# A hybrid encoder on one core: the attention weights of one head turned by VectorE blocks and a trip through DRAM instead of by TensorE

## The chip, the cores and the metric

The kernel runs on one NeuronCore of a Trainium2 chip. TensorE multiplies matrices, VectorE and ScalarE work elementwise, GpSimd (POOL) splits weights here, SyncE (SP) issues the loads. Each engine works through its own list in order and waits on semaphores. The metric is the device time of one execution in microseconds (us), as the median of several runs.

## The reference

Two pre-norm residual layers over 512 tokens of width 1024. Each layer projects the normed input and runs three token mixers side by side: A, a gated linear attention; B, a differential softmax attention of 4 heads; C, a dilated-window softmax attention of 8 heads of 64 channels. Each is gated with a SiLU path, the three are projected, merged by sigmoid gates and projected again. All inputs are float32. For the third branch, whose three window patterns amount to one softmax over keys with a log-count mask:

```
s = einsum('qd,kd->qk', qc, kc) * hd ** -0.5 + log_count_mask
p = exp(s - max(s)) ; w = p / sum(p)
o_c = w @ vc ; y_c = o_c * silu(c_g)
```

## The kernel before, in words

Channels lie on partitions and tokens along the free dimension, except for the attention weights: a tile of them has 128 queries on partitions and 512 keys along the free dimension. To multiply them with the values, the keys must come to the partitions, so each tile is turned, 128x128 piece by piece.

A layer runs four groups (a Python call for the first, a hardware loop for the other three). A group computes one head of A, one of B and two of C (head 0 and 1 of the group). Its projections are matmuls of weights that were split into a high part `wh` and a low part `wl` by GpSimd (L410 to L427), three matmuls for each of eight pieces. Seven of these projection tiles (`cg`, `m0` to `m5`, 56 steps of three matmuls) are fillers: TensorE does a few steps of them wherever the attention would make it wait (`fill`, L1175).

A group has twelve tiles of attention weights, u = 0 to 11: u = 0 to 3 are B's four blocks of 128 queries, u = 4 to 11 are C's, with block (u - 4) // 2 and head (u - 4) % 2. `scores(p)` on TensorE (L1239) makes two score tiles, j = 2p and 2p + 1. VectorE takes each row's maximum (`row_max`, L940; for C it adds the mask and keeps the negated scores in `sneg`), ScalarE the exponential with its sum (`exp`, L708), VectorE divides into `w[:, u % 2]` (`weights`, L972), TensorE turns it by four transposes into a bank `turn[u % 2]` (`turn_weights`, L1258), and ScalarE copies the bank to `wt` or `wt1` (`turned`, L716). The products with the values (`values`, L1266) come at the end of the group, both heads together.

Between these, ScalarE makes the norm factors of A and B (L752 to L759): two Ln and one Exp, with table loads, right after the merge gate of `m2`. `scores(p)` for p above 4 waits for the maxima up to 2p - 1 (`max_ready`). SP (L360) loads the weight tiles in one list, each as soon as GpSimd has split the tile that lay in its place; the last three loads of a group's loop belong to the next group.

Of the kernel before, what the change touches and what calls it, by code (L numbers as in the profile page):

```python
# [22 lines left out]
P = 128  # L23
DEPTH, S, D = 2, 512, 1024
KT = D // P
QB = S // P
# [34 lines left out]
BRANCH_TILE, OUT_TILE = 1 + NG * NT, 1 + NG * NT + 24  # L61
FILLERS = ["cg", "m0", "m1", "m2", "m3", "m4", "m5"]
# [76 lines left out]

def unit_of(j):  # L140

    return j // 2 if j < 8 else j - 4


def build(nc, x_d, w_d, par_d, up_d, gain_d, cos_d, sin_d, lmask_d, cmask_d, gmask_d, ident_d, out_d, gate_d, xkeep_d):
    with ExitStack() as ctx:
# [97 lines left out]
        turn_done = sig("turn_done", 12)  # L244
# [20 lines left out]
        wt_ready = sig("wt_ready", 12, 1)  # L265
# [24 lines left out]
        w_ready = sig("w_ready", 12)  # L290
# [3 lines left out]
        dve_grp = sig("dve_grp", 35)  # L294
# [15 lines left out]

        swapped = sig("swapped", 2 * 64)
# [41 lines left out]

        def apart(eng):


            eng.sem_inc(s_passed.sem, 1)

        @block.sync
        def _(sp):  # L360
# [4 lines left out]
            def unit(L, row, slot):  # L365
                sp.dma_start(raw_w[:, slot, :, :], w_d[L * ROWS_LAYER + row, :, :].rearrange(
                    "p (t c) -> p t c", c=P)).then_inc(loaded[slot].sem, 16)

            for L in range(DEPTH):
# [12 lines left out]
                with sp.Fori(0, NG) as i:  # L382
                    sp.wait_ge(*soft_ready.at(L * NG + i, 0))
                    sp.dma_start(up[:, :], up_d[L * NG + i, :, :]).then_inc(s_up.sem, 16)
                    for j in range(GU):
# [3 lines left out]
                        unit(L, i * GU + (4 + j), arrival(4 + j)[0])  # L389
                for row in range(BRANCH_ROW + RAW, ROWS_LAYER):  # L390
# [123 lines left out]
        def _(act):  # L514
# [40 lines left out]
            for L in range(DEPTH):  # L555
# [15 lines left out]
                def group(i, first):  # L571
# [136 lines left out]
                    def exp(j):  # L708
                        act.wait_ge(*max_ready.at(G, j + 1))
                        if j >= 4:  # L710
                            act.wait_ge(*w_ready.at(G, unit_of(j - 4) + 1))
# [4 lines left out]
                    def turned(u):  # L716
                        act.wait_ge(*turn_done.at(G, u + 1))
                        if u == 4:
                            act.wait_ge(*out_done.at(G, 3))
                        q = (u if u < 4 else (u - 4) // 2) * P  # L720
                        act.activation((wt if u < 4 or u % 2 == 0 else wt1)[:, :, q:q + P], turn[u % 2][:, :].rearrange("p (k q) -> p k q", k=QB),  # L721
                                       ACT.Copy).then_inc(wt_ready.sem, 1)

# [70 lines left out]
        def _(dve):  # L794
# [30 lines left out]
            for L in range(DEPTH):  # L825
# [45 lines left out]
                def group(i, first):  # L871
# [68 lines left out]
                    def row_max(j):  # L940
# [3 lines left out]
                        else:  # L944
                            b = (j - 8) // 2
# [26 lines left out]
                    def weights(u):  # L972
                        if u >= 2:
                            dve.wait_ge(*turn_done.at(G, u - 1))
# [16 lines left out]

                    dve.wait_ge(*b_parts.at(G, 1))
# [481 lines left out]
```

## Time and profile before

| | us |
|---|---|
| median of 3 runs (lowest, highest) | 1239.95 (1239.26, 1241.86) |
| the profiled execution, its own time | 1237.68 |
| its span, first to last instruction | 1235.9 |
| TensorE busy | 1210.9 (98%) |
| VectorE busy | 695.7 (56%) |
| ScalarE busy | 441.9 (36%) |
| GpSimd busy | 832.1 (67%) |
| TensorE's mean granted clock | 0.996 of full |

TensorE is nearly always busy, so what counts is how long each of its instructions holds the queue: matmuls are pipelined, and the distance from one start to the next is the cost of one, not the busy time shown for it. For the other engines the rows say what released them after an idle time.

### The profile page before, as it was taken

What the parts mean: (1) busy time and instruction counts of PE and PEld (TensorE: products, weight loads), DVE (VectorE), ACT (ScalarE), POOL (GpSimd) and SP (SyncE); (2) the same over time, 40 slices, a digit from 0 to 9 for tenths busy, and PEclk for the clock granted to TensorE, in tenths of its full rate; (3) what the DMA queues carried; (4) which work ended last, traced back from release to release, by engine and by line L of the source; (5) the groups of instructions that cost most, each with busy time, mean ns of one, the idle gap of its engine ahead of it and who ended that gap; (6) DMA issues with size and microseconds to landing.
All of it is one profiled execution on the core that took longest, in us unless ns stands there. A gap on an engine that the chain in (4) does not pass through costs nothing.

```text
span 1235.9 us, 17632 instructions
## 1 busy us (share of the span) xinstructions
PE 1210.9 (98%) x5840; PEld 984.2 (80%) x5840; DVE 695.7 (56%) x1037; ACT 441.9 (36%) x799; POOL 832.1 (67%) x595
## 2 busy tenths in 40 slices
PE   7999999999999999999999999999999999999995
PEld 5877888788878887787888778887887798777884
DVE  6686327532753385677658841583247335648842
ACT  6425523542454235100253453145324532450012
POOL 5787377638762976677749753885488548757881
PEclk9999999999999999999999999999999999999998
DMA  6333233323332333374244222523252314336611
GB/s 241 103 119 113 94 103 109 106 94 113 100 104 93 119 102 129 125 256 154 90 155 145 86 105 77 170 79 107 73 153 90 116 56 148 102 107 232 204 69 68
DMA packets 52079, 148.62 MB, mean 120 GB/s; under 512 B 6848, under 2 KB 8384, under 8 KB 51648
## 3 DMA queue, kind: packets, MB, share of 16 engines
q1 hardware_dynamic: 29088, 103.04, 24.0%
q10 hardware_dynamic: 22944, 44.98, 12.0%
q8 instruction: 25, 0.41, 0.1%
q14 instruction: 22, 0.18, 0.0%
HBM read 114.45 MB, written 16.78 MB: 106 GB/s over the span
## 4 chain that ended last, share of the span: by engine, by line
PE 93%; DVE 3%; DMA 1%; ACT 1%; ACTq 1%; issue 1%; POOLq 0%; POOL 0%; DVEq 0%
PE proj L1098 53%; PE proj L1202 10%; PE turn L1337 4%; PE turn L1263 3%; PE score L1337 3%; PE score L1255 3%; PE score L1256 2%; PE mbank L1271 2%; PE obank L1271 2%; PE mbank L1337 2%; PE obank L1337 2%; PE proj L1116 1%; PE obank L1290 1%; DMA big<-big 1%; DVE yl L1033 1%; PE mbank L1090 1%
## 5 line engine op out<-in xcount | busy, mean ns | idle before, releaser
L426 POOL TENSOR_TENSOR wl<-raw_w,wh 128x512 fp32r<-128x512 f32 x352 | 503.9, 1452 | 31.7 <-POOL wh L417 31.7
L417 POOL TENSOR_SCALAR wh<-raw_w 128x1024 fp32r<-128x1024 f32 x176 | 215.4, 1224 | 284.6 <-issue 101.9
L1098 PE MATMUL proj<-hh,wh 128*128 128x512 f32 x1024 | 405.6, 396 | 0.5 <-DVE big L1060 0.5
L1098 PE MATMUL proj<-hh,wl 128*128 128x512 f32 x1024 | 400.5, 391 | 0.0
L1098 PE MATMUL proj<-hl,wh 128*128 128x512 f32 x1024 | 399.5, 390 | 0.0
L1098 PEld LDWEIGHTS proj<-hh,wl 128*128 128x128 f32 x1024 | 192.2, 188 | 41.8
L1098 PEld LDWEIGHTS proj<-hh,wh 128*128 128x128 f32 x1024 | 192.4, 188 | 41.0 <-issue 1.3
L1098 PEld LDWEIGHTS proj<-hl,wh 128*128 128x128 f32 x1024 | 192.5, 188 | 39.2
L536 ACT ACTIVATE six<-big 128x512 f32<-128x512 f32 x24 | 15.0, 626 | 202.9 <-DVE big L1060 202.9
L949 DVE CUSTOM_DVE_ANT_0 six<-score,lmask 128x512 f32<-128x512 f32 x64 | 43.2, 684 | 66.3 <-PE score L1256 66.3
L907 DVE TENSOR_TENSOR group<-big,group 128x512 f32<-128x512 f32 x24 | 37.5, 1613 | 71.7 <-ACT big L633 71.4
L721 ACT ACTIVATE big<-turn 128x512 f32<-128x512 f32 x96 | 56.1, 593 | 59.8 <-PE turn L1263 59.0
L713 ACT ACTIVATE six<-score,negmax 128x512 f32<-128x512 f32 x64 | 43.5, 685 | 81.5 <-DVE negmax L943 81.5
L1202 PE MATMUL proj<-wh,hh 128*128 128x384 f32 x192 | 64.8, 337 | 0.0
L1202 PE MATMUL proj<-wh,hl 128*128 128x384 f32 x192 | 64.2, 334 | 0.0
L1202 PE MATMUL proj<-wl,hh 128*128 128x384 f32 x192 | 64.1, 334 | 0.0
L1255 PE MATMUL score<-yh 128*128 128x512 f32 x128 | 56.5, 442 | 3.5 <-DVE group L938 3.5
L351 POOL TENSOR_TENSOR yh<-big,yh 64x1024 fp32r<-64x1024 f32 x16 | 38.3, 2396 | 31.7 <-ACT yh L656 30.3
L713 ACT ACTIVATE six<-six,negmax 128x512 f32<-128x512 f32 x64 | 46.0, 718 | 31.3 <-DVE negmax L949 31.3
L1263 PE MATMUL turn<-ident,w 128*128 128x128 f32 x384 | 56.3, 272 | 0.0
L1263 PEld LDWEIGHTS turn<-ident,w 128*128 128x128 f32 x384 | 46.5, 139 | 10.5
L616 ACT ACTIVATE big<-proj 128x512 f32<-128x512 f32 x32 | 19.2, 599 | 95.4 <-PE proj L1098 95.2
(205 smaller groups left out, 1886.8 us busy)
## 6 DMA issues: line engine op xcount, KB each, us to landing
raw_w<-weights SPq DMA_DIRECT2D x175, 512.0 KB, 3.3
gate_scratch<-gstage ACTq DMA_DIRECT2D x48, 256.0 KB, 2.0
six<-gate_scratch ACTq DMA_DIRECT2D x16, 768.0 KB, 5.4
big<-big ACTq DMA_DIRECT2D x64, 128.0 KB, 4.2
yh<-yh ACTq DMA_DIRECT2D x64, 128.0 KB, 2.4
big<-x_t SPq DMA_DIRECT2D x4, 512.0 KB, 6.6
big<-x_t SPq DMA_DIRECT2D x1, 2048.0 KB, 8.9
x_scratch<-big SPq DMA_DIRECT2D x1, 2048.0 KB, 7.3
```

The lines of the kernel that those rows point to most:

```text
L351: return eng.tensor_tensor(yh[other, q_of(n, head):low_of(n, head) + 1:4, :], t[own, 0:2, :], yh[own, q_of(n, head):high_of(n, head) + 1:2 ...
L417: pool.tensor_scalar(wh[:, slot, :, :], src, 1.0, 1.0, ALU.mult, ALU.mult).then_inc(pool_high.sem, 1)
L426: ins = pool.tensor_tensor(wl[:, slot, half, :], src[:, half, :], wh[:, slot, half, :].bitcast(F32), ALU.subtract)
L713: act.activation(probs[:, j % 4, :], src, ACT.Exp, bias=negmax[:, j:j + 1], scale=k, accum_out=sums[:, j:j + 1]).then_inc(exp_done.sem, 1)
L721: act.activation((wt if u < 4 or u % 2 == 0 else wt1)[:, :, q:q + P], turn[u % 2][:, :].rearrange("p (k q) -> p k q", k=QB), ACT.Copy).the ...
L949: dve.tensor_tensor_reduce(sneg[:, j % 2, :], score[j % 2][:, :], lmask[:, S - P - P * b:2 * S - P - P * b], -1.0, 3.0e38, ALU.add, ALU.mi ...
L1098: last = pe.matmul(dst, a[:, slot, k, :], b[:, k, :], start=(k == 0 and a is wh and b is hh), stop=(k == KT - 1 and a is wl))
L1202: last = pe.matmul(proj[b % 2][:, 0:3 * P], a(k)[:, P * b:P * b + P], c[:, 0:3, k, :], start=(k == 0 and n == 0), stop=(k == KT - 1 and n ...
L1255: pe.matmul(score[head][:, :], yh[:, q_of(n, head), q], yh[:, high_of(n, head), :], start=True, stop=False)
L1263: last = pe.transpose(turn[u % 2][:, P * k:P * k + P], w[:, u % 2, P * k:P * k + P], ident[:, :])
L1271: last = pe.matmul(dst, v[:, k, cols], weights[:, k, :], start=(k == 0), stop=(k == QB - 1))
L1337: last = pe.matmul(zbanks[zt % 6][:, :], a[:, SLOT[c % BRANCH_SLOTS], n, :], (yl if is_low else yh)[:, b, :], start=(k == 0 and a is wh an ...
```

## The change

C's tiles are now ordered by head: u = 4 to 7 are head 0's four query blocks, u = 8 to 11 head 1's. Head 1's are turned by TensorE as before. For head 0's (`VIA`):

- VectorE only inverts the row sum (`inverse`), ScalarE multiplies the exponentials by it in place (`scale`), and VectorE transposes 32x32 blocks within the tile into `w` (`turn_32`). Two tiles, u and u + 1, are interleaved by 32 columns in the two halves of `w`.
- SP then stores the pair to a scratch tensor in DRAM (`send`, four DMAs of 32 partitions each, in pieces of 64 elements) and loads it back into `wt1` with the keys on the partitions (`bring`, four DMAs). The first store stands in SP's list behind the second to last load of the group, the rest at the end of the group's loop.
- `turn_32` of the second pair (u = 6, 7) waits until the first store has landed, the divisions of u = 8 and 9 until the second has.
- The columns of head 0's output come in another order, so the last instruction of the branch becomes four on 64x128 (one per query block) and one on 64x512.

```diff
+VIA = list(range(4,8))
+BY_PE = [u for u in range(12) if u not in VIA]
+PAIRS = len(VIA) // 2
...
+        def w_free(G, u):
+
+            if u in VIA:
+                m = VIA.index(u) // 2
+                return sent.at(G, 64 * m) if m else turn_done.at(G, len([n for n in BY_PE if n < u]))
+            if u - 2 in VIA:
+                return sent.at(G, 64 * (VIA.index(u - 2) // 2 + 1))
+            return turn_done.at(G, BY_PE.index(u - 2) + 1)
...
+            def send(G, m):
+
+                sp.wait_ge(*turned_32.at(G, 2 * m + 2))
+                for a in range(4):
+                    sp.dma_start(turned_d[m, :, :, a, :], w[32 * a:32 * a + 32, :, :].rearrange("i n s -> i (n s)").rearrange(
+                        "i (x j) -> i x j", j=64)).then_inc(sent.sem, 16)
+
+            def bring(G, m):
...
+                sp.wait_ge(*sent.at(G, 64 * (m + 1)))
+                k, q = (0 if u >= 4 else QB), 2 * P * (u % 4 // 2)
+                for c in range(4):
+                    sp.dma_start(big[32 * c:32 * c + 32, k:k + QB, q:q + 2 * P], turned_d[m, :, QB * c:QB * c + QB, :, :].rearrange(
+                        "i x a j -> i x (a j)")).then_inc(back.sem, 16)
...
+                        if j == 15:
+                            send(L * NG + i, 0)
+                    bring(L * NG + i, 0)
+                    send(L * NG + i, 1)
+                    bring(L * NG + i, 1)
...
+                    def scale(u):
+
+                        j = 2 * u if u < 4 else u + 4
+                        act.wait_ge(*rs_ready.at(G, VIA.index(u) + 1))
+                        act.activation(probs[:, j % 4, :], probs[:, j % 4, :], ACT.Copy, scale=rs[:, j:j + 1]).then_inc(scaled.sem, 1)
...
                     for u in range(4, 10):
+                        if u < 8:
+                            scale(u)
                         exp(u + 6)
-                        turned(u)
+                        if u >= 8:
+                            turned(u)
...
-                    weights(4)
+                    inverse(4)
                     row_max(10)
+                    turn_32(4)
...
                     for u in range(5, 12):
-                        weights(u)
+                        if u < 8:
+                            inverse(u)
+                        else:
+                            weights(u)
                         if u < 10:
                             row_max(u + 6)
+                        if u < 8:
+                            turn_32(u)
...
-                    dve.scalar_tensor_tensor(y[:, 2 * NG + i, :], mbank[:, :], 0.5, sg[:, 2, :], ALU.mult, ALU.mult).then_inc(y_read.sem, 1)
+                    h0, h1 = rows_of(0), rows_of(1)
+                    for b in range(QB):
+                        dve.scalar_tensor_tensor(tokens(y[h0, 2 * NG + i, :], b), by_token(mbank[h0, :], b), 0.5, tokens(sg[h0, 2, :], b), ALU.mult, ALU.mult)
+                    dve.scalar_tensor_tensor(y[h1, 2 * NG + i, :], mbank[h1, :], 0.5, sg[h1, 2, :], ALU.mult, ALU.mult).then_inc(y_read.sem, 1)
...
-                        turn_weights(u)
+                        if u >= 8:
+                            turn_weights(u)
...
+                    pe.wait_ge(*back.at(G, PAIRS * 64))
+                    pe.wait_ge(*wt_ready.at(G, len(BY_PE)))
```

On VectorE, before, from the division of u = 6 to that of u = 8 (L988 and L990 are the reciprocal and the division, L949 the row maximum with its mask):

```order
L988 RECIPROCAL rs<-sums 128x1 [waits exp_done,turn_done]
L990 TENSOR_SCALAR w<-six,rs 128x512 [waits dve_grp]
L949 ISA six,negmax<-score,lmask 128x512 [waits score_done,exp_done]
L949 ISA negmax 128x1
L988 RECIPROCAL rs<-sums 128x1 [waits exp_done,turn_done]
L990 TENSOR_SCALAR w<-six,rs 128x512 [waits dve_grp]
L949 ISA six,negmax<-score,lmask 128x512 [waits score_done,exp_done]
L949 ISA negmax 128x1
L988 RECIPROCAL rs<-sums 128x1 [waits exp_done,turn_done]
L990 TENSOR_SCALAR w<-six,rs 128x512 [waits dve_grp]
```

The same place in the changed kernel (L1074 inverts, L1021 is the row maximum, L1086 the 32x32 transpose, L1060 and L1062 reciprocal and division of u = 8):

```order
L1074 RECIPROCAL rs<-sums 128x1 [waits exp_done]
L1021 ISA six,negmax<-score,lmask 128x512 [waits score_done,exp_done]
L1021 ISA negmax 128x1
L1086 STREAM_TRANSPOSE w<-six 128x4x4x32 [waits sent,scaled]
L1074 RECIPROCAL rs<-sums 128x1 [waits exp_done]
L1021 ISA six,negmax<-score,lmask 128x512 [waits score_done,exp_done]
L1021 ISA negmax 128x1
L1086 STREAM_TRANSPOSE w<-six 128x4x4x32 [waits sent,scaled]
L1060 RECIPROCAL rs<-sums 128x1 [waits exp_done,sent]
L1062 TENSOR_SCALAR w<-six,rs 128x512 [waits dve_grp]
```

The maximum of score tile 13, the second one shown, now stands behind a transpose that waits for ScalarE's `scaled` and for the store's `sent`, and the division of u = 8 waits for `sent`.

On ScalarE, before, from the merge gate of m2 (L704, with its store L706) through the norm factors (L755 to L759) to the exponential of tile 12 (L713):

```order
L704 ACTIVATE gstage<-proj 128x512 [waits gstored0]
L705 REGISTER_ALU
L706 ISA [waits act_free]
L706 DMA gate_scratch<-gstage 128x512
L755 ACT_TABLE_LOAD
L755 ACTIVATE group<-mbank,cst 128x512 [waits out_done]
L756 REGISTER_ALU
L757 ACTIVATE group<-obank,cst 128x512 [waits out_done]
L759 ACT_TABLE_LOAD
L759 ACTIVATE group<-group 128x1024 [waits act_grp]
L709 REGISTER_ALU
L713 ACTIVATE six,sums<-six,negmax 128x512 [waits w_ready,max_ready]
```

The end of that place in the changed kernel (L831 is the Exp of the norm factors, L791 `scale`, L776 the exponential):

```order
L831 ACT_TABLE_LOAD
L831 ACTIVATE group<-group 128x1024 [waits act_grp]
L790 REGISTER_ALU
L791 ACTIVATE six<-six,rs 128x512 [waits rs_ready]
L772 REGISTER_ALU
L776 ACTIVATE six,sums<-six,negmax 128x512 [waits turned_32,max_ready]
L791 ACTIVATE six<-six,rs 128x512 [waits rs_ready]
```

The scaling of u = 6 stands right behind the norm factors, the scaling of u = 7 behind the next exponential. On SP the group's loop ended, before, with its last loads:

```order
L366 DMA raw_w<-weights 128x1024
L388 REGISTER_ALU
L366 ISA [waits split_done]
L366 DMA raw_w<-weights 128x1024
L382 REGISTER_ALU
L382 COMPARE_AND_BRANCH
```

In the changed kernel, from the first store (L412) on, with the last load (L405) and the two read-backs (L424):

```order
L412 DMA turn_scratch<-w 512x1x64 [waits turned_32]
L412 DMA turn_scratch<-w 512x1x64 x3
L446 REGISTER_ALU
L405 ISA [waits split_done]
L405 DMA raw_w<-weights 128x1024
L421 ISA [waits c_parts]
L424 DMA big<-turn_scratch 32x4x256 [waits sent]
L424 DMA big<-turn_scratch 32x4x256 x3
L410 REGISTER_ALU
L412 DMA turn_scratch<-w 512x1x64 [waits turned_32]
L412 DMA turn_scratch<-w 512x1x64 x3
```

The last load of the loop, and through the loop's end all loads of the next turn of it, now stand behind waits for VectorE and for the stores.

## Rows read from the trace of the kernel before

**Rows 1.** The page: span, and the chain of waits by engine.
```profile
span 1235.9 us, 17632 instructions
PE 93%; DVE 3%; DMA 1%; ACT 1%; ACTq 1%; issue 1%; POOLq 0%; POOL 0%; DVEq 0%
```
**Rows 2.** Timeline of TensorE, turn of u = 8: start, duration, what.
```profile
251.47 0.60 PE L1263 MATMUL turn<-ident,w 128*128 128x128 f32 x4
251.82 0.48 PE L1098 MATMUL proj<-hh,wh 128*128 128x512 f32 x1
252.14 0.40 PE L1098 MATMUL proj<-hl,wh 128*128 128x512 f32 x1
252.37 0.40 PE L1098 MATMUL proj<-hh,wl 128*128 128x512 f32 x1
```
**Rows 3.** Timeline of TensorE, same group: scores(7), the products with the values.
```profile
247.69 0.48 PE L1255 MATMUL score<-yh 128*128 128x512 f32 x1
...
260.93 3.65 PE L1271 MATMUL mbank<-big,group 128*64 128x512 f32 x16
```
**Rows 4.** Timeline of VectorE, same group, around tile u = 5.
```profile
235.50 0.95 DVE L1011 TENSOR_TENSOR yl<-group,yl 128x512 fp32r<-128x512 f32 x1
236.37 0.74 DVE L1012 SCALAR_TENSOR_TENSOR y<-obank,sc,group 128x512 f32 x1
237.03 0.15 DVE L988 RECIPROCAL rs<-sums 128x1 f32<-128x1 f32 x1
237.21 0.49 DVE L990 TENSOR_SCALAR w<-six,rs 128x512 f32<-128x512 f32 x1
237.61 0.68 DVE L949 CUSTOM_DVE_ANT_0 six<-score,lmask 128x512 f32<-128x512 f32 x1
```
**Rows 5.** Timeline of ScalarE, same group: squares, exp(11), the stretch, exp(12).
```profile
234.72 0.59 ACT L747 ACTIVATE yl<-obank 128x512 fp32r<-128x512 f32 x1
...
238.85 0.72 ACT L713 ACTIVATE six<-six,negmax 128x512 f32<-128x512 f32 x1
...
241.38 0.59 ACT L704 ACTIVATE gstage<-proj 128x512 f32<-128x512 f32 x1
...
247.34 0.71 ACT L713 ACTIVATE six<-six,negmax 128x512 f32<-128x512 f32 x1
```
**Rows 6.** Groups of instructions by shape: busy us, mean ns, idle before and releaser.
```profile
L943 DVE TENSOR_REDUCE negmax<-score 128x1 f32<-128x512 f32 x64 | 41.1, 682 | 12.5 <-PE score L1256 12.2
...
L1055 DVE TENSOR_TENSOR hl<-w,hh 128x512 fp32r<-128x512 f32 x16 | 24.2, 1511 | 0.6
...
L529 ACT ACTIVATE yh<-big,gain 128x512 fp32r<-128x512 f32 x16 | 11.3, 708 | 0.0
...
L966 DVE SCALAR_TENSOR_TENSOR state<-state,decay,turn 64x128 f32<-64x128 f32 x32 | 10.8, 337 | 0.9
```
**Rows 7.** DMA issues: queue, count, KB each, median us to landing.
```profile
raw_w<-weights SPq DMA_DIRECT2D x175, 512.0 KB, 3.3
gate_scratch<-gstage ACTq DMA_DIRECT2D x48, 256.0 KB, 2.0
```
**Rows 8.** DMA queue, 241:244, a gate store: packets, MB, share of 16 engines.
```profile
q10 hardware_dynamic: 144, 0.26, 23.5%
```
**Rows 9.** DMA queue, 238.9:239.8, load of the gate matrix in 516-byte rows.
```profile
q1 hardware_dynamic: 58, 0.02, 10.3%
```
**Rows 10.** Last matmul (timeline); stretches with busy time per engine, PEclk, DMA, GB/s.
```profile
1222.93 1.12 PE L1085 MATMUL mbank<-six,mean 128*128 128x512 f32 x2 [0.59 <-ACT six L536]
...
1226.00:1227.00 1.00, 0.00 (x0) 0.00 (x0) 0.17 (x1) 0.99 (x3) 0.00 (x0) 0.79 0.00 0
1227.00:1228.00 1.00, 0.00 (x0) 0.00 (x0) 1.00 (x2) 0.34 (x1) 0.46 (x1) 0.50 0.00 0
```
**Rows 11.** Timeline of VectorE, behind the group's end.
```profile
266.00 0.29 DVE L876 TENSOR_TENSOR up_low<-up,up_high 128x128 fp32r<-128x128 f32 x1 [0.55 <-DVE y L1023]
```
**Rows 12.** Timeline of TensorE, the next group's gate product, which needs it.
```profile
268.79 0.40 PE L1193 MATMUL turn<-low,up_high 128*128 128x512 f32 x1
```
**Rows 13.** Chain of waits in order of time, end of layer 0: start, us, what.
```profile
506.91 3.87 DVE yl L1033 x7
```

More of the change, by code:

```diff
@@ L137, in low_of, with steps_of_weights, build @@
     return 6 * n + 4 + head
+def steps_of_weights():
+    return sum(2 if u in VIA else 3 for u in range(4)) + sum(1 for u in range(4, 12) if u not in VIA)
 def unit_of(j):
     return j // 2 if j < 8 else j - 4
-def build(nc, x_d, w_d, par_d, up_d, gain_d, cos_d, sin_d, lmask_d, cmask_d, gmask_d, ident_d, out_d, gate_d, xkeep_d):
+def build(nc, x_d, w_d, par_d, up_d, gain_d, cos_d, sin_d, lmask_d, cmask_d, gmask_d, ident_d, out_d, gate_d, xkeep_d, turned_d):
     with ExitStack() as ctx:
@@ L289, in build @@
         max_ready = sig("max_ready", 16)
-        w_ready = sig("w_ready", 12)
+        w_ready = sig("w_ready", len(BY_PE))
+        rs_ready = sig("rs_ready", len(VIA))
+        turned_32 = sig("turned_32", len(VIA))
         y_read = sig("y_read", 3, 1)
@@ L309, in build @@
         pool_high = sig("pool_high", ROWS_LAYER)
+        sent = sig("sent", PAIRS * 64)
+        back = sig("back", PAIRS * 64)
         swapped = sig("swapped", 2 * 64)
@@ L1249, in scores @@
                             pe.wait_ge(*copied[1].at(G, 64))
-                        n, b = p // 4, p % 4
-                        q = slice(P * b, P * b + P)
-                        for head in range(2):
-                            pe.matmul(score[head][:, :], yh[:, q_of(n, head), q], yh[:, high_of(n, head), :], start=True, stop=False)
-                            pe.matmul(score[head][:, :], yh[:, q_of(n, head), q], yh[:, low_of(n, head), :], start=False, stop=True).then_inc(score_done.sem, 1)
+                        n = p // 4
+                        for half in range(2):
+                            head, b = (half, p) if n == 0 else ((p - 4) // 2, 2 * (p % 2) + half)
+                            q = slice(P * b, P * b + P)
+                            pe.matmul(score[half][:, :], yh[:, q_of(n, head), q], yh[:, high_of(n, head), :], start=True, stop=False)
+                            pe.matmul(score[half][:, :], yh[:, q_of(n, head), q], yh[:, low_of(n, head), :], start=False, stop=True).then_inc(score_done.sem, 1)
                     def turn_weights(u):
-                        pe.wait_ge(*w_ready.at(G, u + 1))
-                        if u >= 2:
-                            pe.wait_ge(*wt_ready.at(G, u - 1))
+                        turned = BY_PE.index(u)
+                        pe.wait_ge(*w_ready.at(G, turned + 1))
+                        if turned >= 2:
+                            pe.wait_ge(*wt_ready.at(G, turned - 1))
                         for k in range(QB):
@@ L1264, in turn_weights, with values @@
                         last.then_inc(turn_done.sem, 1)
-                    def values(ready, done, *products):
-                        pe.wait_ge(*wt_ready.at(G, ready))
+                    def values(done, *products):
                         for k in range(QB):
@@ L1300, in group @@
                     fill(3)
-                    values(4, out_done, (obank[:, :], slice(P, 2 * P), wt))
+                    pe.wait_ge(*wt_ready.at(G, 4))
+                    values(out_done, (obank[:, :], slice(P, 2 * P), wt))
                     for u in range(4, 10):
```

63 lines of the change are left out of this document (50 added, 13 removed).

## The prediction

> **What bounds the kernel now.** I read the page first: the span and the chain of waits [rows 1]. 93% of the chain is TensorE, so the kernel is a queue of matmuls with little air in it; a matmul taken away shortens the run by its slot, and a wait put into that queue lengthens it by its whole length, since TensorE works in order. Then I followed one group in its steady state, the second of layer 0, on TensorE, VectorE and ScalarE [rows 2 to 5]; in the chain the eight groups of the two layers repeat the same weights stretch piece by piece. All times below are on the clock of that group. There TensorE never stops between its score products, its filler products and its turns: a turn begins where the filler before it ends.
>
> **What is removed.** One turn is four transposes of 128x128. From its start to the next matmul are 0.35 us, and that matmul holds its place 0.32 us where the one behind it holds it 0.23 [rows 2]: 0.35 + 0.09 = 0.44 us. Four turns go per group, 1.76 us, and there are eight groups: 14.1 us. This is the whole possible gain, 1.1%. The four evictions on ScalarE and four divisions on VectorE that go with them were hidden under the fillers and give nothing by themselves.
>
> **What is added, first wait.** The place is the score product pair scores(7) on TensorE, which began at 247.69 [rows 3]. Four turns earlier in the queue are gone, so it could now begin at 247.69 - 1.76 = 245.93. It needs row_max(13), and on VectorE that now stands behind turn_32(6), the 32x32 transpose of the third tile, which needs scale(6) on ScalarE. In ScalarE's order scale(6) comes right behind the stretch that makes the two norm factors (gate copy, two table loads, two Ln, one Exp); that stretch ran from 241.38 to 247.34, 5.96 us [rows 5]. Before, the division of tile 6 needed nothing of ScalarE that stood behind that stretch. When does the stretch begin now? The squares end at 234.72 + 0.59 = 235.31 [rows 5]; scale(4), an SBUF to SBUF copy with a scale, is priced by the nearest such row at 0.71 [rows 6], to 236.02; the transpose turn_32(4) has no row. Between the plainest VectorE pass over 128x512, 0.49 for the division (start of the reciprocal at 237.03 to the next instruction at 237.61 is 0.58 for both [rows 4]), and a slow pass with two inputs of 1.51 [rows 6], I take 0.68, the row of a pass with one element per cycle [rows 6]: to 236.70. The two instructions on obank take 0.87 and 0.66 by their starts [rows 4], to 238.23; a reciprocal 0.2; row_max(11) 0.69 [rows 4], to 239.1; exp(11) 0.72 [rows 5], to 239.8. Then the stretch, to 245.8; scale(6) to 246.5; turn_32(6) to 247.2; the reciprocal of tile 7 and row_max(13) to 248.1. TensorE waits 248.1 - 245.93 = 2.2 us. The bounds of the transpose move this by -0.4 to +1.7, as two transposes lie in that chain.
>
> **What is added, second wait.** The place is turn_weights(8) on TensorE, 251.47 - 247.69 = 3.78 us behind scores(7) [rows 2, 3], so at 248.1 + 3.78 = 251.9. weights(8) now waits until the second send has landed, because it writes into the tile that the send reads. scale(7) ends at 248.1 (exp(12), the reciprocal, then 0.71), turn_32(7) at 248.8. Then the send: four DMAs on SP, together 512 KB, in pieces of 64 elements, 256 bytes: 2048 pieces, 128 for each of 16 engines. No row shows a store of this grain. Bounds: a weight load of the same 512 KB lands in 3.3 us [rows 7], which is the low end; the high end takes each piece as dear as a 2 KB packet of a gate store, where 144 packets took 23.5% of 16 engines over 3 us [rows 8], 11.3 / 144 = 0.078 us. That store lands in 2.0 [rows 7], of which nine packets per engine are 0.7, so 1.3 is fixed, and the high end is 1.3 + 128 x 0.078 = 11.3 us. Nearest in size are the 516-byte packets of the gate matrix load: 58 packets took 10.3% of 16 engines over 0.9 us [rows 9], 0.026 each, with the engines mostly idle between them. I take 0.033 and so 1.3 + 4.2 = 5.5 us, near that row, with a little for the loads and the first read-back beside it. Then sent at 254.3, the division 0.58 [rows 4], turn_weights(8) at 254.9: a wait of 3.0 us.
>
> The Trainium skill, DMA: Bandwidth & Descriptors, section Specifications, gives 512 bytes as the smallest transfer at line rate and says that smaller ones are done as read-modify-write. By that rule the small piece pays twice; the rows above do not show it, as their small packets are loads into SBUF. What it would do here is the third rival below.
>
> **The clock.** TensorE stood still from the end of its last matmul at 1222.93 + 1.12 = 1224.05; the granted clock was 0.79 on average in 1226 to 1227 and 0.50 after [rows 10], so it fell from 2.4 to 1.2 GHz some 2.5 us after the stop. The second wait is longer than that. No row shows the way back; I take it as long as the fall, 2.5 us at half speed, 1.25 us per group. Bounds: nothing, and all 13 us from there to the end of the group's last products at half speed.
>
> The Trainium skill, TensorE: Matmul & The Clock Gate, section Rules for kernel authors, warns of idle gaps between bursts of matmuls for this reason; the trace agrees, with its 2.5 us.
>
> **What is hidden.** The first send, from turn_32(5) at 239.8 to 245.3, ends before scale(6) at 246.5; it would show only from a landing of 6.7 us on. The read-backs are needed by the products at 260.93 [rows 3], nine us behind turn_weights(8), and one follows the second send directly. On SP the load of the next group's "av" weights now stands behind the first send and the next group's "a" load and gate matrix behind the second read-back; "av" is split only after the m4 filler and "a" after the m5 filler, both behind turn_weights(8), so the same wait that holds SP holds their users. If SP's issue of 512-piece DMAs were slow, some us each, this cover would go. The output of the third branch is now five instructions instead of one: four on 64x128, 0.34 each [rows 6], added, 1.35 us. Inside a layer the next instruction behind it was done at 266.29 and is needed at 268.79 [rows 11, 12], 2.5 us later: hidden. At a layer's end the low halves of y follow, on the chain at 506.91 [rows 13]: 1.35 us each in two layers, 2.7 us.
>
> **Sum.** Per group 2.2 + 3.0 + 1.25 - 1.76 = 4.7 us, times 8 is 37.5, with 2.7 at the layer ends 40.2 us. The profiled execution took 1237.68, 2.3 us under the median of the three runs, 1239.95. So 1277.9 by its own time, 1280 as a median.
>
> **Rivals.**
> First, the send is as quick as a weight load, 3.3 us, and the clock holds. The second wait is then 0.8, the sum per group 2.2 + 0.8 - 1.76 = 1.24, in all 12.6 us: about 1252. For it: bytes, not pieces, may set the landing. Against it: nothing stored so finely is in the trace.
> Second, the waits vanish and the kernel is faster. Place: turn_32(6). If ScalarE comes to scale(6) more than 2 us earlier than I reckon, scores(7) finds its maxima, and if the send lands within some 3 us the divided tile 8 is there as well. The gain is then 14.1 - 2.7 = 11.4 us, 1228 to 1229. It decides from a sum of both waits under 1.4 us per group (11.4 / 8). Against it: the 5.96 us stretch stands whole in front of scale(6), and the fillers are too short to cover it.
> Third, each small piece costs double, 0.066 us, a landing of 9.7. Then the first send also ends late, at 249.5 instead of 246.5, and pushes everything behind by 3.0: first wait 5.2, second 7.2, the clock falls twice, 2.5: 13.1 per group, 108 us in all, about 1348. For it: the pieces are 2048 per send, sixteen times the packets of a weight load. Against it: the 0.026 us of the 516-byte packets.
> Fourth, waits and savings nearly cancel, 1.4 to 2 us of waiting, and the time stays at 1240 within measurement.
>
> **How the numbers follow.** The forecast, both waits with a landing of about 4.5 to 7.5 us, 1262 to 1310: 0.55. The quick send, 1245 to 1262: 0.17. The dear pieces, 1310 to 1375: 0.16. The waits vanish: 0.07. They cancel: 0.05. A measurement of this kernel can tell about 0.2% from no change. So faster 0.07, same 0.05, slower 0.88. The range goes from 1250, most of the quick send, to 1330, a third of the dear pieces.
>
> **What would show it.** TensorE's waits must have two new rows, the score product behind VectorE's maximum and the turn behind VectorE's division, eight times each, some 2 and 3 us long; VectorE's division of tile 8 must be released by the store to the scratch tensor; landing of these stores 4 to 7 us; the granted clock must show dips in each group. If the score product does not wait, the ScalarE order was misread; if the landing is under 4 us or over 8, a term was mis-sized. The forecast is wrong if TensorE's waits in the groups sum to under 1.4 us each.

## The result and the profile after

The changed kernel took 1277.49 us (median of four runs, 1276.0 to 1278.54) beside 1239.66 us for the kernel before on the same chip: a ratio of 1.030, 95% interval 1.0283 to 1.0318. It is slower by 37.8 us. The profiled execution of it took 1278.02 us, where 1277.9 was forecast; as a median 1280 was forecast. The total came out, but several terms of it did not, and their errors cancelled.

The page of the changed kernel, span and chain of waits by engine, to be read beside [rows 1]:

```profile
span 1276.0 us, 17484 instructions
PE 81%; DVE 5%; ACT 5%; issue 4%; DMA 3%; SPq 2%; ACTq 1%; POOLq 0%; POOL 0%; DVEq 0%
```

TensorE's part of the chain fell from 93% to 81%, and SyncE's issuing (SPq) and the DMAs came into it. The list of waits on TensorE has two new rows (line that waits, releaser: us in total, times, longest):

```profile
PE turn L1369 <- DVE w L1062: 26.9, 8, 3.9
PE score L1360 <- DVE negmax L1021: 11.1, 8, 1.4
```

Both stand once in each of the eight groups: 1.39 us at scores(7) and 3.36 us at turn_weights(8). In the group that the prediction followed, TensorE's timeline shows them like this; the last column is the idle time ahead of the instruction and what ended it. The two rows are the places of [rows 3] and [rows 2], where no such column stood:

```profile
253.17 0.50 PE L1360 MATMUL score<-yh 128*128 128x512 f32 x1 [1.45 <-DVE negmax L1021]
...
260.45 0.65 PE L1369 MATMUL turn<-ident,w 128*128 128x128 f32 x4 [3.34 <-DVE w L1062]
```

The chain of waits in order of time (start, us, what) tells what is in the second one. It runs from scale(7) over turn_32(7), three DMA issues of SyncE and the landing of the fourth DMA to the division of tile 8 and its turn:

```profile
252.55 0.73 ACT six L791
...
253.31 0.72 DVE w L1086
254.04 0.57 SPq L412
...
254.66 0.63 SPq L412
...
255.33 1.06 SPq L412
...
256.44 3.25 DMA turn_scratch<-w
...
259.91 0.50 DVE w L1062
...
260.45 0.65 PE turn L1369 x4
261.11 4.34 PE proj L1203 x12
```

The last row is the clock: these twelve filler matmuls took 4.34 us here, and 2.78 in the next group, where the chain has

```profile
386.69 2.78 PE proj L1203 x12
```

behind a wait of the same length (3.33 us). In stretches of one microsecond (the columns are the stretch, its length, the busy shares of PE, PEld, DVE, ACT and POOL, the granted clock, the DMA share and GB/s) the clock stood at 1.00 while TensorE waited, fell to half some 1.2 us after TensorE had set in again at 260.45, and was back near 265:

```profile
260.00:261.00 1.00, 0.55 (x5) 0.55 (x6) 1.00 (x4) 0.00 (x0) 0.00 (x0) 1.00 0.27 66
261.00:262.00 1.00, 1.00 (x5) 0.84 (x5) 1.00 (x3) 0.96 (x3) 0.00 (x0) 0.82 0.82 237
262.00:263.00 1.00, 1.00 (x4) 0.74 (x3) 0.96 (x4) 0.34 (x1) 0.00 (x0) 0.50 0.72 222
263.00:264.00 1.00, 1.00 (x4) 0.80 (x3) 0.96 (x4) 0.55 (x1) 0.00 (x0) 0.50 0.65 123
264.00:265.00 1.00, 1.00 (x3) 0.76 (x3) 0.01 (x1) 0.26 (x2) 0.41 (x1) 0.50 0.81 295
265.00:266.00 1.00, 1.00 (x8) 0.82 (x7) 0.08 (x1) 0.08 (x1) 0.82 (x2) 0.97 0.43 172
```

Seven of the eight groups show the fall. In five of them the twelve fillers took 4.33 to 4.34 us; in the other two the turn ran at the lower level as well (1.12 and 1.02 us, fillers 3.85 and 3.98), and the loss is the same, 1.5 to 1.6 us. From one group's turn(8) to the next are 125.6 to 126.1 us after a group with the fall and 124.05 after the one without; before, a group took 120.6.

### The profile page after: what moved, and what is told of

Its sections match the earlier page's. It is cut to its first block, busy times and chain, and to the rows that moved or that the text cites. A ratio compares the mean times of both kernels' runs of the same rounds, so it can differ in the third digit from the quotient of the medians.

```text
span 1276.0 us, 17484 instructions
## 1 busy us (share of the span) xinstructions
PE 1213.1 (95%) x5712; PEld 978.8 (77%) x5712; DVE 695.5 (55%) x1069; ACT 443.9 (35%) x799; POOL 830.4 (65%) x595
## 4 chain that ended last, share of the span: by engine, by line
PE 81%; DVE 5%; ACT 5%; issue 4%; DMA 3%; SPq 2%; ACTq 1%; POOLq 0%; POOL 0%; DVEq 0%
PE proj L1203 46%; PE proj L1307 9%; PE turn L1446 4%; PE score L1446 3%; PE turn L1369 2%; PE mbank L1376 2%; PE obank L1376 2%; DMA turn_scratch<-w 2%; PE mbank L1446 2%; PE obank L1446 2%; PE score L1360 2%; SPq L412 2%; PE score L1361 1%; PE proj L1221 1%; ACT six L791 1%
## 5 line engine op out<-in xcount | busy, mean ns | idle before, releaser
L489 POOL TENSOR_TENSOR wl<-raw_w,wh 128x512 fp32r<-128x512 f32 x352 | 502.8, 1449 | 31.7 <-POOL wh L480 31.7
L1203 PE MATMUL proj<-hl,wh 128*128 128x512 f32 x1024 | 403.6, 394 | 0.0
L1203 PEld LDWEIGHTS proj<-hh,wh 128*128 128x128 f32 x1024 | 195.0, 190 | 42.3 <-issue 1.3
L1021 DVE CUSTOM_DVE_ANT_0 six<-score,lmask 128x512 f32<-128x512 f32 x64 | 43.0, 681 | 64.1 <-PE score L1361 64.1
L776 ACT ACTIVATE six<-six,negmax 128x512 f32<-128x512 f32 x64 | 45.8, 716 | 80.5 <-DVE negmax L1021 80.5
L776 ACT ACTIVATE six<-score,negmax 128x512 f32<-128x512 f32 x64 | 43.5, 685 | 81.8 <-DVE negmax L1015 81.8
L1360 PE MATMUL score<-yh 128*128 128x512 f32 x128 | 56.8, 444 | 13.8 <-DVE negmax L1021 11.1
L1369 PE MATMUL turn<-ident,w 128*128 128x128 f32 x256 | 38.6, 279 | 27.6 <-DVE w L1062 26.9
L1369 PEld LDWEIGHTS turn<-ident,w 128*128 128x128 f32 x256 | 30.8, 143 | 36.6 <-DVE w L1062 30.3
L679 ACT ACTIVATE big<-proj 128x512 f32<-128x512 f32 x32 | 19.2, 599 | 95.4 <-PE proj L1203 95.2
L1361 PE MATMUL score<-yh 128*128 128x512 f32 x128 | 50.5, 394 | 0.0
```

Source lines behind the costliest of these rows:

```text
L489: ins = pool.tensor_tensor(wl[:, slot, half, :], src[:, half, :], wh[:, slot, half, :].bitcast(F32), ALU.subtract)
L776: act.activation(probs[:, j % 4, :], src, ACT.Exp, bias=negmax[:, j:j + 1], scale=k, accum_out=sums[:, j:j + 1]).then_inc(exp_done.sem, 1)
L1021: dve.tensor_tensor_reduce(sneg[:, j % 2, :], score[j % 2][:, :], lmask[:, S - P - P * b:2 * S - P - P * b], -1.0, 3.0e38, ALU.add, ALU.mi ...
L1203: last = pe.matmul(dst, a[:, slot, k, :], b[:, k, :], start=(k == 0 and a is wh and b is hh), stop=(k == KT - 1 and a is wl))
L1360: pe.matmul(score[half][:, :], yh[:, q_of(n, head), q], yh[:, high_of(n, head), :], start=True, stop=False)
L1361: pe.matmul(score[half][:, :], yh[:, q_of(n, head), q], yh[:, low_of(n, head), :], start=False, stop=True).then_inc(score_done.sem, 1)
```

## Experiments

The medians below each stand beside the kernel before in the same session (1239.4 to 1240.6 us), and differences are taken against that. "The kernel after" is the changed kernel.

**e1, the gain alone.** Head 0's scaling, transposes, stores and read-backs are left out; its turns are still gone from TensorE.

```
-                        if u < 8:
-                            scale(u)
...
-                        if u < 8:
-                            turn_32(u)
...
-                            send(L * NG + i, 0)
-                    bring(L * NG + i, 0)
...
-                    pe.wait_ge(*back.at(G, PAIRS * 64))
```

> Leaves out: head 0's weights are not scaled, not transposed, not stored and not brought back; its product with the values reads what lies in wt1, so the third branch's first head is not computed. What is left of the change is its gain: four turns less per group, and the five-piece output. Theory (a turn holds TensorE's queue 0.40 to 0.44 us, nothing else goes on the path): 1239.7 - 8 x 4 x 0.40 to 0.44 (12.8 to 14.1) + 1.8 at the layer ends = 1227.4 to 1228.7. Rival (the turns lay in slack that TensorE must wait out anyway): 1239 to 1242, with new waits of TensorE in place of the turns.

Measured: 1225.87 us, ratio 0.988 (0.9862 to 0.9904), and neither of the two rows of waits. A group takes 118.8 us, 1.85 less than the 120.6 of before, or 0.46 per turn. The time is 1.5 us under the range that was expected. So the arithmetic of the removal held, and the loss lies in what was put in its place.

**e2, the maximum first.** The reciprocal of tile 7 and row_max(13) stand ahead of turn_32(6) on VectorE.

```
-                        if u < 8:
+                        if u < 7:
                             inverse(u)
...
-                        if u < 10:
+                        if u < 10 and u != 7:
                             row_max(u + 6)
+                        if u == 6:
+                            inverse(7)
+                            row_max(13)
```

> row_max(13) and the reciprocal of tile 7 are put ahead of turn_32(6) on VectorE. Theory (both waits of TensorE hang on one chain that ends at the second store; TensorE's first wait only delays its arrival at the second): the first wait of 1.4 us per group goes, the second grows from 3.4 to about 4.5 us, and the time stays within 3 us of 1277.5, 1274 to 1277. Rival (the two waits add up as two separate costs): 8 x 1.4 = 11 us less, 1266.

Measured: 1282.46 us, ratio 1.034 (1.0316 to 1.0361). Both theories missed: beside the kernel before it is 41.8 us slower, 4 us more than the kernel after (2.9 more in the profiled executions). The first wait is gone, but TensorE only comes earlier to the second one, whose end is set by scale(7), turn_32(7) and the send. Its list of waits has one row in place of two, with the same sum (38.1 against 26.9 + 11.1):

```profile
PE turn L1372 <- DVE w L1062: 38.1, 8, 4.9
```

What it loses more is clock. In one stop of nearly 5 us the clock had already fallen before TensorE set in, so that the turn itself ran at the lower level, and after it the fillers (one stretch, then the chain):

```profile
258.00:259.00 1.00, 0.00 (x0) 0.00 (x0) 0.06 (x1) 0.00 (x0) 0.00 (x0) 0.50 0.23 54
```
```profile
259.68 1.11 PE turn L1372 x4
260.80 4.19 PE proj L1206 x12
```

All eight groups show it here, with 1.1 us for seven of the turns (0.65 at full clock) and 3.7 to 4.6 for the twelve fillers: some 15.6 us lost over the run, against 10.9 in the kernel after. Two stops in a row, of 1.4 and 3.4 us, cost less than one of their sum.

**e3, a tile of their own for head 1's weights**, in a buffer that is free by then, so that the divisions of tiles 8 and 9 wait for no send.

```
+        w_late = group[:, 8:10, :]
...
-                return sent.at(G, 64 * (VIA.index(u - 2) // 2 + 1))
+                return out_done.at(G, 4)
...
-  dve.tensor_scalar(w[:, u % 2, :], probs[:, j % 4, :], rs[:, j:j + 1], None, ALU.mult).then_inc(w_ready.sem, 1)
+  dve.tensor_scalar(w_late[:, u % 2, :], probs[:, j % 4, :], rs[:, j:j + 1], None, ALU.mult).then_inc(w_ready.sem, 1)
...
-  last = pe.transpose(turn[u % 2][:, P * k:P * k + P], w[:, u % 2, P * k:P * k + P], ident[:, :])
+  last = pe.transpose(turn[u % 2][:, P * k:P * k + P], (w if u < 4 else w_late)[:, u % 2, P * k:P * k + P], ident[:, :])
```

> Head 1's divided weights go to a tile of their own (the place of qhat and kend, free by then), so their division no longer waits for the second store; nothing else changes. Theory (the second wait is this write after read, and with it goes the fall of the clock): 3.4 + 1.8 us per group less, 8 x 5.1 = 41 us: 1236 to 1238; the first wait stays at 1.4 us. Rival (the second store and its read-back are late for the products too): TensorE waits before the products with the values instead, 2 to 4 us per group, 1255 to 1270.

Measured: 1238.51 us, ratio 0.998 (0.9973 to 0.9995). As the theory said, half a microsecond above its range. The second wait and the slower clock are gone, the mean clock is back at 0.997, and the first wait stands as it was:

```profile
PE score L1361 <- DVE negmax L1022: 11.6, 8, 1.7
```

The second send lands no earlier than before; nothing needs it now. This one buffer is worth 40 us, 5.0 per group: 3.4 of waiting, and most of the rest clock.

**e4, coarse pieces.** Each of the four DMAs stores 32 rows of 4 KB in place of 512 pieces of 256 bytes.

```
-  sp.dma_start(turned_d[m, :, :, a, :], w[32 * a:32 * a + 32, :, :].rearrange("i n s -> i (n s)").rearrange(
-      "i (x j) -> i x j", j=64)).then_inc(sent.sem, 16)
+  sp.dma_start(turned_d.rearrange("m i x b j -> m (i x b j)")[m, 32 * 1024 * a:32 * 1024 * (a + 1)].rearrange("(i e) -> i e", e=1024),
+      w[32 * a:32 * a + 32, :, :].rearrange("i n s -> i (n s)")).then_inc(sent.sem, 16)
```

> The stores write rows of 4 KB, 32 per DMA, in place of 512 pieces of 256 bytes; the scratch then holds the elements in another order, so head 0's weights are brought back in the wrong order. Same bytes, same DMAs, same waits. Theory (the grain makes the store long, by SP's issue of 3.4 us for four DMAs and by the pieces): from the transpose to the landing 3 to 4 us in place of 5.7, the second wait 1.0 to 1.7 us, the clock does not fall: 8 x (2.0 + 1.8) = 30 us less, 1245 to 1250. Rival (the trip to DRAM and its fixed latency make it, whatever the grain): 1270 to 1278.

Measured: 1261.33 us, ratio 1.017 (1.0143 to 1.0197), between the two. The chain at the same place:

```profile
250.84 0.31 SPq L412
...
251.20 0.42 SPq L412
...
251.66 0.42 SPq L412
...
252.13 3.35 DMA turn_scratch<-w
```

Sixteen times fewer pieces shorten the send by 1.0 us, from 5.65 (254.04 to 259.69) to 4.64, and all of that is issue: three issues take 1.3 us with their gaps instead of 2.4. The landing of the last DMA is no shorter, 3.35 against 3.25. The wait fell to 2.3 us, and in seven of eight groups the clock stayed up.

**e6, one DMA per send**, of 128 rows of 4 KB.

```
...
-                for a in range(4):
-                    sp.dma_start(turned_d[m, :, :, a, :], w[32 * a:32 * a + 32, :, :].rearrange("i n s -> i (n s)").rearrange(
-                        "i (x j) -> i x j", j=64)).then_inc(sent.sem, 16)
+                sp.dma_start(turned_d.rearrange("m i x b j -> m (i x b j)")[m, :].rearrange("(i e) -> i e", e=1024),
+                             w[:, :, :].rearrange("i n s -> i (n s)")).then_inc(sent.sem, 16)
```

> Each pair of tiles is stored by one DMA of 128 rows of 4 KB in place of four DMAs of 512 pieces of 256 B (the elements land in another order in DRAM; all else stays). Against e4_coarse_store (four DMAs, 4 KB rows, 1261 us, wait of 2.3 us at turn(8), send 4.75 us) it changes only the number of DMAs. Theory: four issues one behind another (2.26 us in e4) are the larger part of what e4 left; one DMA lands in about 3.3 us as a weight load of this kernel does, the send takes 3.3 to 3.5 us, the second wait falls to 0.9 to 1.1 us a group, the clock stays up, and the time is 1249 to 1253. Rival: a trip of the whole 512 KB that does not depend on the number of DMAs: the send stays at 4.6 to 4.8 us and the time at 1259 to 1263.

Measured: 1245.6 us, ratio 1.004 (1.0029 to 1.0058): further than the theory went, and against its rival. The chain and the list of waits:

```profile
249.37 2.69 DMA turn_scratch<-w
```
```profile
PE turn L1368 <- DVE w L1061: 4.1, 8, 1.4
PE score L1359 <- DVE negmax L1020: 12.0, 8, 1.6
```

The same 512 KB in one DMA are down in 2.7 us: 0.7 less for the landing and no issues ahead of it. One DMA in place of four was worth 1.95 us of a send, the size of the pieces 1.0. Two things beside the number change with it. The rows of one DMA come from all 128 partitions, and the same 128 rows took less of the engines: by the DMA queues' busy shares 1.3 us of 16 engines (80.5% of 250.1 to 251.7 us) against 2.2 in e4 (60.8% of 251.6 to 255.2). And a gate store of 256 KB, which lies within the send in the kernel after and in e4 (19.2% and 21.2% of the engines, 0.8 us), begins here only when the rows are nearly done. How the 1.95 divides among these is not shown. The Trainium skill, DMA: Bandwidth & Descriptors, section Rules for kernel authors, advises one transfer over all 128 partitions in place of transfers to parts of them; e4 against e6 agrees, 4.64 us to 2.69. A doubled cost of the small pieces, weighed in the prediction as a rival, does not show where the grain alone differs: the 2,048 pieces of the kernel after took 2.4 us of 16 engines (60.6% of 255.4 to 259.4 us), 0.019 us each, beside 2.2 for the 4 KB rows of e4.

**e8, two issuers.** SyncE issues two of the second send's DMAs, ScalarE the other two behind exp(13); the pieces stay at 256 bytes.

```
-                for a in range(4):
+                for a in range(2 if m else 4):
...
+                            act.wait_ge(*turned_32.at(G, 4))
+                            for a in range(2, 4):
+                                act.dma_start(turned_d[1, :, :, a, :], w[32 * a:32 * a + 32, :, :].rearrange("i n s -> i (n s)").rearrange(
+                                    "i (x j) -> i x j", j=64)).then_inc(sent.sem, 16)
```

> The second send's four DMAs are issued by two engines: two by SyncE as before, two by ScalarE behind exp(13). The bytes and the pieces of 256 B stay. Theory: the second send's 5.7 us are 3.4 us of issue, one DMA behind another, and then the landing of the last; with two each the last is issued about 1.7 us after the first, the send takes 4.0 to 4.4 us, the second wait falls to about 1.8 us a group, the clock falls in few groups, and the time is 1250 to 1258. Rival: the 2,048 pieces themselves take the time on the DMA engines whoever issues them: the send stays at 5.2 to 5.7 us and the time at 1272 to 1278.

Measured: 1268.81 us, ratio 1.024 (1.0217 to 1.0257), between the two ranges. One issue now stands ahead of the last landing, 0.7 us with its gap in place of 2.4, but that landing takes 1.1 us more:

```profile
251.50 0.65 ACTq L835
...
252.20 4.35 DMA turn_scratch<-w
```

The send took 5.04 us, 0.6 less. In 252.7 to 256.6 us the two queues keep the DMA engines busy for 52.1% and 31.7% of the time, a gate store among it, so with the issue split the engines have little room left. How much of the longer landing is due to the small pieces is not shown, as no run issues coarse ones from two engines. The Trainium skill says in the same page, section Issuing engines are not separate DMA queues, that a second issuer saves only the time to issue; here it saved 1.7 us of that and gave 1.1 back.

**e7, fillers ahead of the wait.** Five more steps of fillers, which lie in the same queue behind it, stand ahead of turn(8), and fewer ahead of the later turns.

```
-                        fill(3 if u in (5, 7) else 4)
+                        fill({5: 3, 7: 3, 8: 9, 9: 2}.get(u, 4))
...
-                    fill(4)
+                    fill(2)
...
-                    fill(3)
+                    fill(2)
```

> Only the order of TensorE's queue changes: of the projection matmuls that fill the turns, five steps more stand ahead of turn(8), and turns 9, 10 and 11 and the values behind them have two each in place of four, four and three. Theory: the second wait (3.4 us a group) is idle time for which there was work that stood behind it; with it ahead the wait goes, the clock stays up behind it, and 3.4 + 1.6 us a group are saved, 40 us: 1237 to 1243. Rival: the work taken from the later turns only moves the wait to them (each then waits for its weights or for its PSUM): the row of turn(8) goes but others of the same size come, and the time stays within 1265 to 1278.

Measured: 1267.89 us, ratio 1.022 (1.0197 to 1.024): the rival. In the group that begins near 250 us the wait at turn(8) is down to 0.23, and turn(9) has a new one:

```profile
260.11 0.66 PE L1369 MATMUL turn<-ident,w 128*128 128x128 f32 x4 [0.23 <-DVE w L1062]
...
264.12 0.66 PE L1369 MATMUL turn<-ident,w 128*128 128x128 f32 x4 [1.96 <-DVE w L1062]
```

In four of the eight groups the clock fell behind this stop of 2 us (1.00 in 387 to 388 us, 0.50 in 389 to 390); here it did not.

**e9, three steps instead of five**, with the four steps between turns 8 and 9 left in place, to see whether that new wait came from taking those. The diff is against e7.

```
-                        fill({5: 3, 7: 3, 8: 9, 9: 2}.get(u, 4))
+                        fill({5: 3, 7: 3, 8: 7}.get(u, 4))
```

> As e7_fillers_ahead, but only three filler steps (nine matmuls, 2.1 us) are put ahead of turn(8), and the four steps between turns 8 and 9 stay; the two places behind lose two and one. In e7 turn(9) waited 1.96 us, with only two steps ahead of it and two additions to y on VectorE ahead of its division, which took 1.22 and 1.76 us there and 0.69 each in the kernel after. Theory: the new wait of e7 came from the fillers taken from between the two turns; with four steps there (2.8 us) turn(9) waits 0 to 0.3 us, turn(8) 3.4 - 2.1 = 1.3, and the clock stays up: 2 us of waiting and 1.5 of slow clock less per group than in the kernel after, 1248 to 1253. Rival: VectorE's chain to the next divisions sets the end whatever TensorE has in between; the waits of turns 8 and 9 still sum to 2.2 us or more and the time stays at 1262 to 1270.

Measured: 1261.31 us, ratio 1.017 (1.0154 to 1.0188). The rival was right on the waits, with 17.9 us over both turns as against 18.2 in e7, and 0.7 us off on the time. The clock stayed up (mean 0.997), which is worth some 11 of the 16 us gained over the kernel after; the wait at the turns fell by 9, from 26.9, and more stops and small new waits took some of it back. What holds turn(9) is VectorE. Its timeline in e9, between the divisions of tiles 8 and 9:

```profile
257.98 1.22 DVE L1122 TENSOR_TENSOR y<-y,group 128x512 f32 x1
259.12 1.78 DVE L1123 TENSOR_TENSOR y<-y,group 128x512 f32 x1
260.82 0.15 DVE L1060 RECIPROCAL rs<-sums 128x1 f32<-128x1 f32 x1
```

In the kernel after the same two took 0.69 each, in all eight groups; in e9 1.21 and 1.77 at least. And this is what GpSimd does at that time in e9:

```profile
256.13 1.05 POOL L480 TENSOR_SCALAR wh<-raw_w 128x1024 fp32r<-128x1024 f32 x1 [4.34 <-PE proj L1203]
257.36 2.99 POOL L489 TENSOR_TENSOR wl<-raw_w,wh 128x512 fp32r<-128x512 f32 x2 [0.18 <-POOL wh L480]
```

GpSimd's splitting is released by the filler matmuls. Filler matmuls that run earlier release it earlier, and it then lies beside VectorE's additions; in the kernel after it began 2.4 us after their end. That fillers were missing between the turns (the theory) is only part of it. The Trainium skill, Advanced Engine Details and Errata, section GPSIMD Details, says that GpSimd shares a read and a write interface with VectorE, in conflict where VectorE has two inputs in SBUF; the rows agree, with 0.69 us alone and 1.2 to 1.8 beside the split. One group of e7 shows the two apart. In its sixth group the send landed later, and the split, whose last part ran from 877.55 to 880.24, lay beside the first addition only:

```profile
877.55 2.69 POOL L489 TENSOR_TENSOR wl<-raw_w,wh 128x512 fp32r<-128x512 f32 x2 [0.18 <-POOL wh L480]
```
```profile
879.63 1.16 DVE L1122 TENSOR_TENSOR y<-y,group 128x512 f32 x1
880.72 0.68 DVE L1123 TENSOR_TENSOR y<-y,group 128x512 f32 x1
```

The second addition, 1.76 in the seven other groups, took 0.68, and turn(9) stood 2.89 us behind turn(8) in place of 4.01. No run took the split away in every group.

**e5, both edits**, e2's order and e3's own tile. The diff is that of e2 and of e3 together.

> Two edits at once: the reciprocal of tile 7 and row_max(13) stand ahead of turn_32(6) on VectorE (the edit of e2_max_first), and head 1's scaled weights go to a tile of their own, so that the scaling of tile 8 waits for no send (that of e3_own_tile). Theory: the change's cost is made of these two waits and of the slower clock behind the second; each edit removes one and together they leave neither, so the row 'score <- negmax' is gone as in e2 (11.1 us in the kernel after) and the row 'turn <- w L1062' as in e3 (26.9 us). What is left is the work that was taken from TensorE, shown by e1_gain_alone as 1225.9 us, plus up to 0.3 us a group for the read-back: 1226 to 1229, some 1% under the kernel before. Rival: the second send and its read-back are long enough to be late for head 0's values once nothing ahead of them waits any more: then a new row stands at the values matmuls of about 1 us a group and the time is 1232 to 1238.

Measured: 1226.74 us, ratio 0.989 (0.9876 to 0.9907): faster than both kernels by 1.1% and 4%, and 2 us from what e1 left without any trip through DRAM. Its list of waits on TensorE has no score row behind a maximum and no turn row of the kind any more. What is left of the read-back is one row:

```profile
PE mbank L1380 <- DMA big<-turn_scratch: 0.3, 1, 0.3
```

So the read-back, with all that stands before it, fits behind the fillers. With e3 it also prices the first wait: 10.5 us between them, 1.3 per group.

The send, put together (us in the chain of the second group; issues ahead of the last DMA with their gaps, landing of the last DMA from the start of its issue, and their sum):

| run | DMAs and pieces | issues | last landing | send | wait at turn(8), mean |
|---|---|---|---|---|---|
| after | 4 with 256 B | 2.40 | 3.25 | 5.65 | 3.36 |
| e8 | 2 and 2 from two engines, 256 B | 0.70 | 4.35 | 5.04 | 2.7 |
| e4 | 4 with 4 KB | 1.29 | 3.35 | 4.64 | 2.3 |
| e6 | 1 with 4 KB | 0 | 2.69 | 2.69 | 0.5 |

## Why the prediction was right, and where not

| step | predicted | measured | by |
|---|---|---|---|
| removal, per turn | 0.44 | 0.46 | e1 |
| first wait, per group | 2.2 | 1.39 | waits; e3 against e5 |
| send | 5.5 | 5.65 | chain |
| second wait, per group | 3.0 | 3.36 | waits |
| clock, per group | 1.25 | 1.56, in seven of eight | chain |
| sum per group | 4.7 | 4.8 | group to group |
| layer end, each | 1.35 | 0.88 | timeline |

**The sum came out by luck.** The measured terms of a group give 1.39 + 3.36 + 1.56 x 7/8 - 4 x 0.46 = 4.3, not 4.8. The rest is a cost of a stop that the prediction left out and the list of waits does not count. Matmuls overlap, so the queue loses more than the idle time: from the start of the matmul ahead of the first stop to the score product are 1.83 us (251.34 to 253.17) in place of 0.23, so 1.60 for a wait of 1.45, and that product then holds its place for 0.34 instead of 0.23. The second stop costs 0.15 and 0.06 more in the same way, together some 0.5 per group. A first wait reckoned 0.8 too long, and layer ends reckoned 0.9 too long in all, made up for this and for a second wait and a clock reckoned too short.

**The first wait was mis-sized.** Its mechanism is the one forecast: row_max(13) behind turn_32(6), behind scale(6), behind the stretch of the norm factors. These are ScalarE's first row of the stretch and scale(6), then turn_32(6) and row_max(13) on VectorE:

```profile
245.07 0.57 ACT L767 ACTIVATE gstage<-proj 128x512 f32<-128x512 f32 x1
...
251.02 0.71 ACT L791 ACTIVATE six<-six,rs 128x512 f32<-128x512 f32 x1
```
```profile
251.76 0.71 DVE L1086 STREAM_TRANSPOSE w<-six 128x512 f32<-128x512 f32 x1 [4.35 <-ACT six L791]
...
252.44 0.67 DVE L1021 CUSTOM_DVE_ANT_0 six<-score,lmask 128x512 f32<-128x512 f32 x1
```

From 245.07 to 251.02 are 5.95 us, as forecast (5.96), and the transpose, taken as 0.68, is 0.71. What was too long were the steps ahead of the stretch and the reciprocals: the two instructions on obank were taken at the starts of [rows 4], 1.53 us, where the first was a slow one (0.95); here they took 1.23. The two reciprocals, reckoned at 0.2 each, hold VectorE for 0.07 and 0.04. So the maximum was there 0.6 us sooner than reckoned, and TensorE came to it 0.15 later. A duration taken from a row that was itself disturbed went into the sum as if it were the instruction's own.

**The send had the right total and the wrong make-up.** The prediction took a fixed 1.3 us and 128 pieces of 0.033 per engine. The runs show something else: pieces sixteen times larger save 1.0 us, not most of 4.2, one DMA in place of four saves nearly 2, and of 5.65 us 2.4 were issue. Issue of a DMA with many pieces was mentioned as a risk for the loads in SyncE's list and then not put into the send. A piece took 0.019 us of an engine (worked out under e6), not 0.033, so 2.4 us in place of 4.2. The total fell on the mark by luck, because 0.033 was chosen near a row of loads into SBUF. The second wait is 0.36 longer than forecast, since TensorE, less held up by the first, came to it 0.4 us sooner.

**The clock** fell as forecast, but it stayed down longer than the 2.5 us that were assumed: 1.56 us lost in twelve fillers, against 1.25. And one group in eight, after the same wait, shows no fall, while e7 has falls behind stops of 2 us; so the length of a stop alone does not settle it, and what does is open. What the prediction quotes of the Trainium skill, TensorE: Matmul & The Clock Gate, stands there in the section Why this matters for your kernels; the runs agree that idle gaps between matmuls cost clock, 1.56 us at a time in the kernel after.

**The layer end** was priced at four times 0.34 from [rows 6]; the four together took 0.88, 0.22 each, and that is the added time, as the instruction of 64x512 behind them takes no less than the one before did:

```profile
525.01 0.88 DVE L1127 SCALAR_TENSOR_TENSOR y<-mbank,group 64x128 f32 x4 [7.63 <-PE mbank L1376]
525.90 0.69 DVE L1128 SCALAR_TENSOR_TENSOR y<-mbank,group 64x512 f32 x1
```

**What was said to be hidden was hidden.** turn_32(6) waits for ScalarE and not for the first send, TensorE has no row for a read-back, and SyncE's late loads give no new wait on TensorE.

**The rivals.** The quick send is e6 in the flesh: with a send of 2.7 us the time was 1245.6, where the rival said 1252 for 3.3. The vanishing waits needed both edits of e5 and gave 1226.7, where 1228 to 1229 stood. Waits and savings cancel in e3, with 1.45 us of waiting left per group. The dear pieces did not come.

## What to carry to other kernels

A transfer that nothing waits for costs next to nothing (2 us in the whole run, e5 against e1), and the same transfer costs 5 us a time if a buffer is written again before it has landed: ask first which later instruction reuses the source, and give it another tile. Where two waits follow one another on the bound engine, taking away the first alone moved its time into the second (e2); the whole gain came only with both gone (e5). Moving independent work ahead of a wait also moves what that work releases, here GpSimd's splitting onto VectorE's additions, so the gain must be counted with its neighbours.

## What the runs showed of the hardware

- Issue on SyncE depends on the number of pieces, but not on that alone: of four DMAs one behind another the issues took 0.57, 0.63, 1.06 and 1.0 us with 512 pieces of 256 bytes each, and 0.31, 0.42, 0.42 and 1.0 with 32 rows of 4 KB. The first three add up ahead of the last landing.
- 512 KB from SBUF to DRAM landed in 2.7 us as one DMA and in 4.6 as four, with rows of the same 4 KB (the four beside a gate store of 256 KB).
- VectorE's addition of two tiles of 128x512 float32 in SBUF took 0.69 us alone and 1.2 to 1.8 beside GpSimd's split (e7, e9).
- With the clock down, twelve fillers took 4.34 us instead of 2.78. Behind waits of 3.1 to 3.9 us seven groups of eight lost it (after), behind 2.3 to 3.0 four of eight (e8), behind 2.2 to 2.5 one of eight (e4), and behind 2.0, closely after a shorter one, four of eight (e7).
- VectorE's 32x32 transpose of 128x512 float32 takes 0.71 us, about as long as a row maximum.
